# Gate B and projection B as one Strassen step each, in a hybrid layer on one core

**Profiler page.** How to read it: one execution, slowest core, us unless ns; L and a number is a source line. 1 busy time by engine, 2 the same in 40 slices (tenths; PEclk the granted TensorE clock), 3 DMA queues, 4 the chain that set the end, 5 groups by cost and what they waited for, 6 DMA issues and landing times.

```text
span 1274.6 us, 22941 instructions
## 1 busy us (share of the span) xinstructions
PE 1245.4 (98%) x9068; PEld 1192.0 (94%) x9068; DVE 612.9 (48%) x1225; ACT 504.2 (40%) x1049; POOL 257.2 (20%) x119
## 2 busy tenths in 40 slices
PE   5999999999999999999999999999999999999998
PEld 5999999999999999899999999999998999999885
DVE  6656757585747565500000166666666103435222
ACT  6553544535353633611111255555555314113111
POOL 1131312132222313121222111111110113332000
PEclk9999999999999999999999999999999999999999
DMA  6212130312122121211112311111101212321231
GB/s 204 70 37 67 37 83 19 82 30 71 54 63 68 33 68 37 63 36 49 49 49 44 100 34 33 33 33 33 33 17 37 58 49 63 84 69 60 106 120 38
DMA packets 137281, 73.72 MB, mean 58 GB/s; under 512 B 37585, under 2 KB 133666, under 8 KB 137218
## 3 DMA queue, kind: packets, MB, share of 16 engines
q1 hardware_dynamic: 137234, 73.08, 20.8%
HBM read 63.85 MB, written 10.22 MB: 58 GB/s over the span
## 4 chain that ended last, share of the span: by engine, by line
PE 52%; DVE 5%; ACT 2%; issue 0%; ACTq 0%
PE pj L1009 35%; PE pj L1025 4%; DVE scores L1673 3%; PE pj L1374 3%; PE ps_a L1374 1%; PE ps_e L1374 1%; PE ps_a L1232 1%; PE ps_a L1260 1%; ACT scores L879 1%; PE ps_e L1260 1%; PE ps_b L1374 1%; PE ps_d L1374 1%; PE ps_c L1374 1%; DVE scores L1685 1%; PE ps_c L1232 1%
## 5 line engine op out<-in xcount | busy, mean ns | idle before, releaser
L1009 PE MATMUL pj<-xn_h,w_h 128*128 128x352 f32 x1656 | 541.3, 327 | 1.3 <-ACT sgb L915 1.3
L1009 PE MATMUL pj<-xn_h,w_l 128*128 128x352 f32 x1656 | 532.3, 321 | 0.0
L1009 PE MATMUL pj<-xn_l,w_h 128*128 128x352 f32 x1656 | 531.4, 321 | 0.0
L587 POOL TENSOR_TENSOR w_l<-w_raw,w_h 128x1024 fp32r<-128x1024 f32 x82 | 199.6, 2434 | 764.1 <-ACT w_h L659 737.1
L1009 PEld LDWEIGHTS pj<-xn_h,w_h 128*128 128x128 f32 x1656 | 310.8, 188 | 9.0 <-issue 6.3
L1009 PEld LDWEIGHTS pj<-xn_l,w_h 128*128 128x128 f32 x1656 | 311.7, 188 | 0.3
L1009 PEld LDWEIGHTS pj<-xn_h,w_l 128*128 128x128 f32 x1656 | 311.0, 188 | 0.0
L659 ACT ACTIVATE w_h<-w_raw 128x1024 fp32r<-128x1024 f32 x80 | 84.4, 1054 | 115.1 <-PE pj L1009 100.3
L1627 DVE TENSOR_TENSOR mg<-sg,pj 128x352 f32 (+1 forms) x24 | 12.4, 521 | 153.1 <-PE pj L1009 150.2
L1009 PE MATMUL pj<-hl_l,w_h 128*128 128x352 f32 x168 | 54.2, 323 | 0.0
L1009 PE MATMUL pj<-hl_h,w_l 128*128 128x352 f32 x168 | 54.2, 323 | 0.0
(11 more groups left out here) (412 smaller groups left out, 2078.8 us busy)
## 6 DMA issues: line engine op xcount, KB each, us to landing
w_raw<-in_w_in_dram SPq DMA_DIRECT2D x132, 256.0 KB, 3.4
x_t<-in_x_prompt_dram SPq DMA_DIRECT2D x8, 512.0 KB, 8.1
s<-in_state_hgrn_dram SPq DMA_DIRECT2D x8, 512.0 KB, 4.2
out_dram<-s SPq DMA_DIRECT2D x8, 512.0 KB, 3.2
w_raw<-in_w_pa_dram SPq DMA_DIRECT2D x16, 256.0 KB, 3.0
w_raw<-in_w_pb_dram SPq DMA_DIRECT2D x16, 256.0 KB, 4.8
wo_raw<-in_w_out_dram SPq DMA_DIRECT2D x8, 512.0 KB, 3.9
x_o<-in_x_prompt_dram SPq DMA_DIRECT2D x8, 512.0 KB, 4.1
```

What stands on the lines that cost most here:

```text
L587: g.tensor_tensor(w_l[p][:], w_raw[p][:], w_h[p][:].bitcast(F32), ALU.subtract).then_inc(w_lo_ready, 1)
L1009: mm = nc.tensor.matmul(pj[g][:, 0:W], w[:, kt, :], x[:, kt, span(g)], start=(kt == 0 and m == 0), stop=(kt == KT - 1 and m == 2))
```

**Timings so far.**

| | before |
|---|---|
| median of 3 runs | 1277.19 us (1275.93 to 1278.2) |
| the profiled execution, its own time | 1276.35 us |
| its span in the profile | 1274.6 us |
| TensorE busy | 1245.4 us (98%), granted clock 0.998 of full |
| VectorE / ScalarE / GpSimd busy | 612.9 / 504.2 / 257.2 us |

**Reference program.**

```python
xn = rmsnorm(x, norm_in)
qa, fa, ia, za, qb, kb, vb, zb, ga, gb = in_projection(xn, w_in)
...
ob, ck, cv = swa_fn(qb, kb, vb, b_sinks)
hb = ob * jax.nn.silu(zb.astype(jnp.float32))
pa = jnp.einsum('btc,cd->btd', ha.astype(x.dtype), w_pa)
pb = jnp.einsum('btc,cd->btd', hb.astype(x.dtype), w_pb)
merged = jax.nn.sigmoid(ga.astype(jnp.float32)) * pa + jax.nn.sigmoid(gb.astype(jnp.float32)) * pb
y = x + jnp.einsum('btd,de->bte', merged.astype(x.dtype), w_out)
```

**Change tried.** Each of the two weights and the data are cut in halves along the inner dimension, the weight's output columns are taken as even and odd blocks, and the tokens as two halves of 528. Strassen's form (Winograd's variant, with sums carried over) makes 7 products of quarter size instead of 8: P1 to P7. A product is 8 accumulations (4 pairs of column blocks, j, by 2 runs of 264 tokens) of 4 x 3 matmuls. Gate B takes them in the order 1, 2, 7, 6, 3, 4, 5, projection B in 1, 2, 7, 6, 4, 5, 3. Sums of weight quarters (S1, S2, S4, V7, V3) and the low parts (L) are GpSimd's, high parts (H) and copies of results (`keep`) are ScalarE's, sums of data (T, R) and of results (U, c, d, e) are VectorE's. High and low parts of the weights lie in a ring of 4, one place per j, so that one place is refilled after the pair of accumulations that read it. Gate B's P1 and part of P2 run inside the last head pair. The merged branch A is written to DRAM before the attention and comes back in quarters during projection B. `w_out` is now loaded in four parts, two of them after the last product.

```diff
+HALF = T // 2
+SUB = HALF // 2
+PAIRS = KT // 2
+SUBS = 2 * PAIRS
+GB_ORDER = [1, 2, 7, 6, 3, 4, 5]
+PB_ORDER = [1, 2, 7, 6, 4, 5, 3]
...
+            for j in range(2):
+                sp.wait_ge(dve_done, dve.at(("pa", HEADS - 1), "m2"))
+                sp.dma_start(mg_d[:, 4 * j:4 * j + 4, :], mg[:, 4 * j:4 * j + 4, :]).then_inc(mg_parked, 16)
...
+            def low(step, into, value, high):
+                g.wait_ge(act_done, when(act, step.replace("L", "H") if "L" in step else step))
+                g.tensor_tensor(into, value, high.bitcast(F32), ALU.subtract).then_inc(pool_done, pool.tick(("gb" if step in pool.names["gb"] else "pb", 0), step))
+
+            def low_of(stage, n, j, value):
+                low(f"{stage}L{n}_{j}", ring(w_l, j), value, ring(w_h, j))
+
+            def combine(step, into, a_, b_, op):
+                g.tensor_tensor(into, a_, b_, op).then_inc(pool_done, pool.tick(("gb" if step in pool.names["gb"] else "pb", 0), step))
+
+            def sums(stage, j, with_s4):
+
+                g.wait_ge(r_loaded["21"], 64 if stage == "g" else 192)
+                g.wait_ge(r_loaded["22"], 64 if stage == "g" else 192)
+                combine(f"{stage}S1_{j}", R_of("21", j), R_of("21", j), R_of("22", j), ALU.add)
+                g.wait_ge(pool_done, when(pool, f"{stage}S1_{j}"))
+                combine(f"{stage}S2_{j}", R_of("11", j), R_of("21", j), R_of("11", j), ALU.subtract)
+                if with_s4:
+                    g.wait_ge(pool_done, when(pool, f"{stage}S2_{j}"))
+                    combine(f"{stage}S4_{j}", R_of("12", j), R_of("12", j), R_of("11", j), ALU.subtract)
+
+            def third(stage, j):
+
+                g.wait_ge(pool_done, when(pool, f"{stage}S2_{j}"))
+                g.wait_ge(pe_done, when(pe, f"{stage}P2_{2 * j + 1}"))
+                combine(f"{stage}V7_{j}", ring(v_l, j), R_of("22", j), R_of("11", j), ALU.subtract)
...
+            g.wait_ge(slot_done, SLOTS * GB)
+            combine("gT3a", half_of(xf_l, 0, 1), half_of(xn_l, 1, 1).bitcast(F32), half_of(xn_l, 0, 1).bitcast(F32), ALU.subtract)
+            low_of("g", 2, 0, R_of("12", 0))
+            low_of("g", 2, 1, R_of("12", 1))
+            combine("gT3b", half_of(xf_h, 0, 1), half_of(xn_h, 1, 1).bitcast(F32), half_of(xn_h, 0, 1).bitcast(F32), ALU.subtract)
+            g.wait_ge(pool_done, when(pool, "gT3b"))
+            combine("gT3v", half_of(xf_l, 0, 1), half_of(xf_l, 0, 1), half_of(xf_h, 0, 1), ALU.add)
+            low_of("g", 2, 2, R_of("12", 2))
+            low_of("g", 2, 3, R_of("12", 3))
+            low("gT3", half_of(xn_l, 0, 1), half_of(xf_l, 0, 1), half_of(xn_h, 0, 1))
+            for j in each:
+                sums("g", j, False)
...
+            for j in each:
+                low_of("p", 1, j, R_of("11", j))
+            for j in each:
+                low_of("p", 2, j, R_of("12", j))
+            for j in each:
+                sums("p", j, True)
+            third("p", 0)
+            for j in each:
+                if j < 3:
+                    third("p", j + 1)
+                low_of("p", 7, j, in_ring(j))
+            for n, a_ in ((6, "11"), (4, "22"), (5, "21"), (3, "12")):
+                for j in each:
+                    low_of("p", n, j, R_of(a_, j))
+            for x in "ABCD":
+                low(f"wo{x}", wo_part(x, 1), wo_part(x, 2), wo_part(x, 0))
...
+            def high_of(stage, n, j):
+
+                order = GB_ORDER if stage == "g" else PB_ORDER
+                source = {1: "11", 2: "12", 6: "11", 4: "22", 5: "21", 3: "12"}.get(n)
+                if stage == "g" and n == 1:
+                    a.wait_ge(slot_done, SLOTS * (GB - 1 + j // 2))
+                elif n == 1:
+                    a.wait_ge(pe_done, when(pe, f"gP5_{2 * j + 1}"))
+                else:
+                    a.wait_ge(pe_done, when(pe, f"{stage}P{order[order.index(n) - 1]}_{2 * j + 1}"))
+                if n in (1, 2, 4):
+                    a.wait_ge(r_loaded[source], 64 if stage == "g" else 192)
+                else:
+                    a.wait_ge(pool_done, when(pool, stage + {7: "V7", 6: "S2", 5: "S1", 3: "V3" if stage == "g" else "S4"}[n] + f"_{j}"))
+                value = ring(v_l, j) if n == 7 or (stage, n) == ("g", 3) else R_of(source, j)
+                high(f"{stage}H{n}_{j}", ring(w_h, j), value)
+
+            def keep(step, i, into, bank):
+
+                n = "P1" if step[1] == "U" else "P7"
+                a.wait_ge(pe_done, when(pe, f"{step[0]}{n}_{i}"))
+                high(f"{step}{i}", sub_of(into, i), bank[:, 0:SUB])
...
+            def product(stage, n, i, bank, start=True, ready=None):
+
+                j, k, h = i // 2, *moving[stage][n]
+                if i % 2 == 0:
+                    t.wait_ge(act_done, when(act, f"{stage}H{n}_{j}"))
+                    t.wait_ge(pool_done, when(pool, f"{stage}L{n}_{j}"))
+                cols = slice(h * HALF + i % 2 * SUB, h * HALF + (i % 2 + 1) * SUB)
+                passes = ((ring(w_h, j), xn_h), (ring(w_h, j), xn_l), (ring(w_l, j), xn_h))
+                for kt in range(4):
+                    if ready and i == 0:
+                        t.wait_ge(dve_done, when(dve, f"{ready}{kt}"))
+                    for m, (w, x) in enumerate(passes):
+                        mm = nc.tensor.matmul(bank[:, 0:SUB], w[:, kt, :], x[:, 4 * k + kt, cols],
+                                              start=(start and kt == 0 and m == 0), stop=(kt == 3 and m == 2), skip_group_check=not start)
+                step = f"{stage}P{n}_{i}"
+                phase = next(ph for ph in ("swa_l", "swa_s", "gb", "pb") if step in pe.names[ph])
+                mm.then_inc(pe_done, pe.tick((phase, 0), step))
+
...
+                    first_products(0, 3)
...
+                    first_products(3, 7)
...
+                    first_products(7, 8)
+                    second_products(0, 2)
...
-            with nc.tensor.Fori(1, 3) as j:
-                B = Blocks(GB, 2, j)
-                for m in range(2):
-                    for g in range(SLOTS):
-                        t.wait_ge(act_done, act.at(("gb", j - 1), f"g{3 * m + g}") - SLOTS)
-                        slot(B(m), g)
-            gb = Blocks(GB, 2, 3)
-            for g in range(SLOTS):
-                t.wait_ge(act_done, act.at(("gb", 1), f"g{3 + g}"))
-                slot(gb(0), g)
-            t.wait_ge(act_done, act.at(("gb_l", 0), "g2"))
-            slots(gb(1), xn_h, xn_l, tile_read=gb_tile_read)
...
+            t.wait_ge(pool_done, when(pool, "gT3"))
+            for i in subs:
+                if i == 4:
+                    t.wait_ge(dve_done, dve.at(here, "h"))
+                product("g", 7, i, eight[i])
+            for i in subs:
+                t.wait_ge(act_done, when(act, f"gW{i}"))
+                product("g", 6, i, eight[i], ready="gT2l")
+            for i in subs:
+                t.wait_ge(dve_done, when(dve, f"gU2_{i}"))
+                product("g", 3, i, eight[i])
+            for i in subs:
+                t.wait_ge(dve_done, when(dve, f"gP3_{i}"))
+                product("g", 4, i, eight[i], ready="gT4l")
+            for i in subs:
+                t.wait_ge(dve_done, when(dve, f"c21_{i}"))
+                product("g", 5, i, eight[i], ready="gT1l")
+
+            t.wait_ge(pool_done, when(pool, "pB11_3"))
+            for i in subs:
+                t.wait_ge(dve_done, when(dve, f"c22_{i}"))
+                product("p", 1, i, eight[i])
+            t.wait_ge(pool_done, when(pool, "pB21_3"))
+            for i in subs:
+                t.wait_ge(act_done, when(act, f"pU{i}"))
+                product("p", 2, i, eight[i], start=False)
+            for i in subs:
+                t.wait_ge(dve_done, when(dve, f"e11_{i}"))
+                product("p", 7, i, eight[i], ready="pT3_")
+            for i in subs:
+                t.wait_ge(act_done, when(act, f"pW{i}"))
+                product("p", 6, i, eight[i], ready="pT2_")
+            for i in subs:
+                t.wait_ge(dve_done, when(dve, f"pU2_{i}"))
+                product("p", 4, i, eight[i], ready="pT4_")
+            for i in subs:
+                t.wait_ge(dve_done, when(dve, f"d21_{i}"))
+                product("p", 5, i, eight[i], ready="pT1_")
+            for i in subs:
+                t.wait_ge(dve_done, when(dve, f"d22_{i}"))
+                product("p", 3, i, eight[i], start=False, ready="pB22_")
 
...
+            def add_up(where, stage, i):
+
+                v.wait_ge(pe_done, when(pe, f"{stage}P6_{i}"))
+                v.wait_ge(act_done, when(act, f"{stage}W{i}"))
+                tt(sub_of(U, i), sub_of(U, i), eight[i][:, 0:SUB], ALU.add).then_inc(dve_done, done(where, f"{stage}U2_{i}"))
+                v.wait_ge(dve_done, when(dve, f"{stage}U2_{i}"))
+                tt(sub_of(U3, i), sub_of(U3, i), sub_of(U, i), ALU.add).then_inc(dve_done, done(where, f"{stage}U3_{i}"))
+
```

(235 more changed lines are left out.)

399 lines of the change are left out of this document (240 added, 159 removed).

**Effect.** New time over old: 1.0307, so slower.

The changed kernel takes 1316.64 us (median of 4 runs, 1316.12 to 1318.7) against 1276.89 us before: ratio 1.0307, 95% interval 1.0285 to 1.0329. It is 39.7 us slower; 22 us of saved matmul time were forecast, and a sum of 1270 us.

A forecast was written before the change was run, and what follows sets the result against it. TensorE was taken as the bound where the change acts. From 1277 us: 22 less for matmuls, 12 more for the GpSimd gap, 3 for ScalarE's copies, 2 less for stage borders, 2 for small waits: 1270 us, 8 in 10 between 1258 and 1283.

The forecast's parts named there:

- Saved matmul time: Gate B and projection B: 1344 matmuls of 264 columns take 158.6 us against 181 us before, 22 us less.
- a floor of 140 ns from weight loads: Strongest way to a slower end: weight loads take turns with 264-column matmuls, products take 188 us, kernel about 1299 us.
- The gap before the third product of projection B: Projection B: GpSimd's queue lets P7 start 24 us after P2, not 11.3, a gap near 12 us.
- VectorE at no cost: Whole change: VectorE has slack; no time was added for it.
- The last head pair: Last head pair, TensorE already idling 3 us in 40: ScalarE's copies enter the softmax chain, 3 us more.
- The parking of branch A in DRAM: Branch A's trip to DRAM and back: it has slack; no time was added for it.
- late loads of the output weights: End of the kernel: the first output columns give 22 us for these loads.

**Why the prediction was wrong.**

The main cause of the slower kernel is the work that the Strassen form gives to GpSimd: it excludes VectorE's instructions with two SBUF inputs, and is excluded by them, and in one place its queue is too long by the length of its operations alone. With that work narrowed to a few columns and the rest kept, the kernel took 1262.38 us, 54.3 us less than the changed kernel and 15 us less than the old one.

- **Saved matmul time: right.** 22 us were forecast from the pitch at two widths, 118 ns a matmul; the trace has 121.0 ns at 264 columns and 160.0 ns at 352, which is 21.7 us. The slower way that was named, a floor of 140 ns from weight loads (a figure that no row of the old kernel gives), did not come: stretches without a gap issue one per 119 to 121 ns.
- **The gap before the third product of projection B: right in kind, too small.** Twelve sums, two differences and a low part queue on GpSimd ahead of it. A gap of 12 us was forecast, 16.7 us came. The length of one operation was overestimated (1.4 to 1.7 us; alone it takes 1.28 us), so the 15 should have taken 19.2 us. They took 24.4 us, because VectorE's sums of 2112 columns held GpSimd up; two of them took 3.4 and 3.3 us. They also began 3.6 us into the second product, not 2. With a shorter queue (the four sums that only the last product needs moved back) that gap fell by 9.5 us, the product after it lost 4.9 us, and the kernel took 1313.57 us.
- **VectorE at no cost: the step that failed.** The prediction said that VectorE has slack, gave no reason, and put no time for it into the sum. But an instruction with two SBUF inputs waits for a whole GpSimd operation, and the reverse: sums of 528 columns took 0.70 us with GpSimd narrowed and 1.22 us with it whole. Three products of gate B (P6, P3 and P4) took 13.4, 16.5 and 20.2 us; with GpSimd narrowed they took 11.6 to 11.7 us. With VectorE's data sums of gate B narrowed alone the kernel took 1302.26 us (one run), 14.4 us less.
- **The last head pair: wrong cause, too small.** 3 us were put down to ScalarE's copies. In the trace three GpSimd sums of 4.8 to 5.1 us block one softmax instruction of VectorE each (0.28 us alone), and TensorE waits 10.5 us in one piece. With these three sums narrowed the kernel took 1303.40 us, 13.2 us less, with every copy still there.
- **The last product of projection B: not foreseen.** It takes 22.4 us, against 16.2 us with GpSimd narrowed: VectorE comes to its operand's low parts late. This is the exclusion again, in the last three products themselves. In both runs VectorE still waits for the first result of P4, so it brings no lag along; from there to the last low part it needs 30.9 us, against 25.4 us with GpSimd narrowed. Its products of two SBUF tiles (`G<-G,c_t`) take 594 ns instead of 433 on average there, its sums with an operand in PSUM 0.42 us in both.
- **The clock.** Nothing was reckoned for it. After the gap of 16.7 us the granted clock is at its lower level, 1.2 GHz, and the first 24 matmuls take 5.56 us where 24 take 2.9 us. A stretch of the kernel after (length, busy us of PE, PEld, DVE, ACT, POOL, granted clock, DMA share, GB/s) and its chain (start us, us, what):

```profile
1137.00:1142.00 5.00, 4.98 (x23) 5.00 (x23) 5.00 (x6) 2.38 (x5) 5.00 (x4) 0.50 0.01 2
```

```profile
1137.02 2.98 PE ps_a L1487 x12
1140.00 2.58 PE ps_b L1487 x12
1142.58 1.45 PE ps_c L1487 x12
```

In all, 95 matmuls of the new products started 180 to 300 ns after the one before, about 0.1 us more than at full clock. 74 of them lie where the granted clock is at the lower level: some 7 us that the gaps cost on top of themselves.

- **The sum.** The old time less the measured saving is 1276.9 - 21.7 = 1255.2 us; with GpSimd narrowed the kernel took 1262.4 us, 7.2 us more, and with its work whole 54.3 us more again, the 1316.6 us measured. The 7.2 us were not taken apart by a run. The traces show what is of that size: with GpSimd narrowed TensorE's waits from 930 us on are 8.7 us in sum (2.7 before the last product, 2.5 on the low parts of the output weights, 1.8 on the softmax), against 5.7 us in the old kernel, and 43 matmuls still run at the lower clock, some 4 us.

The parking of branch A in DRAM had the slack that was claimed: the trace shows no engine waiting for it to come back. Of the late loads of the output weights ScalarE waited 5.9 us for one, and TensorE waited 1.4 us at the output product. In the two largest gaps DMA moved 0 to 1 GB/s.

**What to carry to other kernels.**

A product saved on TensorE is paid for in elementwise work; add up that work for VectorE and GpSimd together, as one queue, wherever VectorE's operands both lie in SBUF and GpSimd reads SBUF. In a trace the sign is an instruction that takes a multiple of its usual time and ends with one of the other engine, or about its own length after it; no wait is shown for it, so compare the mean of a group with its shortest, and look at what the other engine did meanwhile. A long GpSimd operation holds a chain of short VectorE ones for its whole length: here 14.6 us of sums in the last pair cost 13.2 us.

**What the runs showed of the hardware.**

- Exclusion for the whole length of an instruction, in both directions: 0.28 us became 4.79 us on VectorE, 1.30 us became 2.41 us on GpSimd. An instruction of VectorE with one operand in PSUM took 425 ns with GpSimd narrowed and 426 ns with it whole, so it takes no part.
- GpSimd's time for a short operation is small: a low part of 16 columns took 0.32 us and one of 512 took 1.28 us. The 1041 ns for 128 columns in the kernel before, from which a fixed cost of 0.9 us was read, was therefore no fixed cost. It fits the same exclusion, and the trace of before had it already: each of the eight began while VectorE was at work on `qI<-qI,q`, with both inputs in SBUF, and ended 0.31 to 0.32 us after it. One of them (start us, us):

```profile
136.13 1.25 DVE L1540 TENSOR_TENSOR qI<-qI,q 128x1056 f32<-128x1056 f32 x1
...
136.65 1.05 POOL L602 TENSOR_TENSOR v<-v_tok,v 32x128 fp32r<-32x128 f32 x1 [9.82 <-ACT v L771]
```

- The pitch of fp32r matmuls (median distance of two starts) is close to a straight line in the columns: 121, 160 and 231 ns at 264, 352 and 512.
